# One program for mixer, routing and expert loop of a hybrid layer with 32 experts; routing goes tile by tile between the mix products

### What is the reference?

```python
h = h + gate_m * (merged @ w_mix_out)                      # "mix product", 512x1024 by 1024x1024
u = rms_norm(h, norm_ffn_w) * (1.0 + scale_f) + shift_f
logits = u @ w_router + b_router                           # 32 experts
top_vals, top_idx = lax.top_k(logits, 4)
probs = softmax(top_vals)                                  # the "shares"
# for each block of tokens of one expert e
hid = u[toks] @ w1[e] + b1[e]                              # w1[e] is 1024x2048, 8 MB
glu, lin = split(hid); glu = min(glu, 7); lin = clip(lin, -7, 7)
act = glu * sigmoid(1.702 * glu) * (lin + 1.0)
y[toks] += probs * (act @ w2[e] + b2[e])                   # w2[e] is 1024x1024, 4 MB
h = h + gate_f * y
out = rms_norm(h, norm_final_w)
```

### Which lines change?

The three programs ahead of the final sum become one. The mix product of tile 1 comes after the row sums that the second program began with. The logits of a tile, its count, its positions and its slot products are done tile by tile, between the halves of mix product 3 and after it. The slot products carry token numbers only (128 columns for 256). The spread of the token table still precedes block 0; ranks, extra list and the slot products and spread of the shares are issued within block 0, after its weight chunks 1, 4, 6 and 7. The stores of h2 and u2 move from the sync queue to the scalar queue. The loads of the second program's inputs and of the first chunks are issued in another order, some while the mixer still runs.

```diff
@@ TensorE
+                mix_product(pe, 0)
+                for r in range(4):
+                    if r % 2 == 0:
+                        pe.wait_ge(ada_done, KD * (r // 2 + 1))
+                    ...                                    # row sums, as before
+                mix_product(pe, 1)
+                pe.wait_ge(mix_read, 1)
+                mix_product(pe, 2)
+                turn(0)
+                pe.wait_ge(mix_read, 2)
+                mix_product(pe, 3, halves=(0,))
+                logits(0)
+                turn(1)
+                mix_product(pe, 3, halves=(1,), between=lambda k: count(0) if k == 4 else None)
+                logits(1)
+                turn(2)
+                slots(0)
+                logits(2)
+                count(1)
+                turn(3)
+                slots(1)
+                logits(3)
+                count(2)
+                slots(2)
+                count(3)
+                slots(3)
-                for j in range(16):
-                    pe.wait_ge(slot_ready, j + 1)
-                    pe.wait_ge(slot_row_ready, j + 1)
-                    pe.matmul(ps[:, 3, 0:2 * P], slot_row[:, j % 2, :], slot_col[:, j % 2].rearrange("p a n -> p (a n)"),
-                              start=(j == 0), stop=(j == 15)).then_inc(slot_used, 1)
+                pe.wait_ge(tab_ready, 2)
+                spread(0)
+                def shares():
+                    for j in range(TT * TOP):
+                        pe.wait_ge(slot_ready, TT * TOP + j + 1)
+                        pe.matmul(ps[:, 4, 0:P], slot_row[:, j, :], slot_col[:, j % TOP, :],
+                                  start=(j == 0), stop=(j == 15)).then_inc(slot_used, 1)
+                def spread_shares():
+                    pe.wait_ge(tab_ready, 3)
+                    spread(1).then_inc(spread_done, 1)
+                first_block = {1: ranks, 4: extras, 6: shares, 7: spread_shares}
                 ...
                         w1_chunk(b, k, c % RAWS)
+                        if b == 0 and k in first_block:
+                            first_block[k]()
                     turn_rows(b + 1, landed(b + 1))
                     if b >= 1:
+                        if b == 1:
+                            pe.wait_ge(bt_ready, 2)
@@ VectorE
+                def columns(t, a, used):
+                    for j in range(TOP * t, TOP * (t + 1)):
+                        if t >= 1 or used:
+                            dve.wait_ge(slot_used, used + j - TOP + 1)
+                        dve.tensor_scalar(slot_col[:, j % TOP, :], iota, qcol[:, j:j + 1], vv[:, a, j:j + 1],
+                                          ALU.is_equal, ALU.mult).then_inc(slot_ready, 1)
+                join(0)
+                normed(0)
+                join(1)
+                normed(1)
+                join(2)
+                normed(2)
+                top(0)
+                put(0)
+                join(3)
+                top(1)
+                normed(3)
+                put(1)
+                top(2)
+                put(2)
+                top(3)
+                put(3)
                 ...
+                dve.wait_ge(pexp, 1)                       # after the block table, ahead of block 0's clamp
+                ...
+                for t in range(TT):
+                    columns(t, 1, 4 * TT)
+                dve.wait_ge(slot_used, 8 * TT)
+                dve.tensor_copy(tab[:, 1, :], ps[:, 4, 0:P]).then_inc(tab_ready, 1)
+                dve.wait_ge(spread_done, 2)
+                dve.tensor_copy(wgt4[:].rearrange("p g n -> p (g n)"), ps[:, 3, :]).then_inc(bt_ready, 1)
@@ GpSimd
+                for t in range(TT):                        # after the bias subtractions and the memsets
+                    pool.wait_ge(columns_ready, t + 1)
+                    for j in range(TOP * t, TOP * (t + 1)):
+                        pool.tensor_scalar(slot_row[:, j, :], iota, pos[:, j:j + 1], None,
+                                           ALU.is_equal).then_inc(slot_row_ready, 1)
+                pool.wait_ge(tab_ready, 1)
+                for s in range(2):
+                    pool.wait_ge(stored_u[s], 16 * TT // 2)
+                gather(0)
@@ SyncE (loads)
+                for n in (2, 3):                           # once the last large product of the mixer is done
+                    load_chunk(sp, n, 0)
+                ...
+                for n in (0, 1):                           # once the mixer's weights are split
+                    load_chunk(sp, n, 0)
+                ...
+                sp.wait_ge(mix_done, TT)
+                for n in (6, 7):
+                    load_chunk(sp, n, 0)
+                for n in (8, 9, 12):
+                    load_chunk(sp, n, 1)
+                sp.wait_ge(row_ready_v, 1)
+                sp.wait_ge(bias_ready, 2)
+                for n in (4, 5):
+                    load_chunk(sp, n, 0)
+                sp.wait_ge(u2_ready, TT)
+                for n in (10, 13, 14, 15):
+                    load_chunk(sp, n, 1)
+                sp.wait_ge(slot_used, 4 * TT)
+                sp.wait_ge(counted, TT + 1)
+                load_chunk(sp, 11, 1)
```

More of the change, by code:

```diff
@@ L597, in layer_kernel, with mix_product @@
         mix_done = sem("mix_done")
-        def mix_product(pe, t):
-            for n in range(2):
+        def mix_product(pe, t, halves=(0, 1), between=None):
+            for n in halves:
                 pairs = []
@@ L613, in mix_product @@
                 mm = exact3(pe, ps[:, 4 + 2 * (t % 2) + n, :], pairs, wait_k)
-            mm.then_inc(mix_done, 1)
+            if halves[-1] == 1:
+                mm.then_inc(mix_done, 1)
+        bias_in = sem("bias_in")
+        hs_zero = sem("hs_zero")
+        bias_hi = sem("bias_hi")
+        bias_mid = sem("bias_mid")
+        bias_ready = sem("bias_ready")
+        raw_in = [sem(f"raw_in{s}") for s in range(RAWS)]
+        x_used = sem("x_used")
+        sequence = plan()
+        chunks = [(0, "w1", j) for j in range(8)]
@@ new lines, in layer_kernel, with raw_slot, weights @@
+        for b in range(1, NSTATIC):
+            chunks += [(b, "w1", j) for j in range(8)] + [(b - 1, "w2", j) for j in range(4)]
+        place = {item: n for n, item in enumerate(chunks)}
+        def raw_slot(slot):
+            return raw_a[:, slot, :] if slot < 12 else raw_b[:, slot - 12, :]
+        def weights(eng, slot, expert, part, j):
+            one = bass.ds(expert, 1)
+            if part == "w1":
+                src = w1[0, one, j * P:(j + 1) * P, :].rearrange("e p n -> p (e n)")
+                dst = raw_slot(slot)
+            else:
+                src = w2[0, one, 2 * j * P:2 * (j + 1) * P, :].rearrange("e (k p) n -> p (e k) n", p=P)
+                dst = raw_slot(slot).rearrange("p (k n) -> p k n", k=2)
+            eng.dma_start(dst, src).then_inc(raw_in[slot], 16)
@@ new lines, in load_chunk @@
+        def load_chunk(eng, n, expert):
+            if n >= RAWS:
+                eng.wait_ge(x_used, n - RAWS + 1)
+            weights(eng, n % RAWS, expert, *chunks[n][1:])
+        row_sum = sem("row_sum")
+        row_ready_a = sem("row_ready_a")
+        row_ready_v = sem("row_ready_v")
+        wf_in = sem("wf_in")
+        wr_in = sem("wr_in")
+        xt_in = [sem(f"xt_in{s}") for s in range(2)]
+        mix_read = sem("mix_read")
+        h2_ready = sem("h2_ready")
+        h2_sq = sem("h2_sq")
@@ new lines, in layer_kernel @@
+        stored_h = [sem(f"stored_h{s}") for s in range(2)]
+        stored_u = [sem(f"stored_u{s}") for s in range(2)]
+        gathered = [sem(f"gathered{s}") for s in range(2)]
+        gathered_5 = sem("gathered_5")
+        hs_turned = sem("hs_turned")
+        hsT_ready = sem("hsT_ready")
+        sel_ready = sem("sel_ready")
+        tok_ready = sem("tok_ready")
+        tok5_ready = sem("tok5_ready")
+        row_ready = sem("row_ready")
+        wcol_ready = sem("wcol_ready")
+        glu_ready = sem("glu_ready")
@@ new lines, in layer_kernel @@
+        sig_ready = sem("sig_ready")
+        hid_read = sem("hid_read")
+        gs_ready = sem("gs_ready")
+        act_ready = sem("act_ready")
+        a_turned = sem("a_turned")
+        aT_ready = sem("aT_ready")
+        y_ready = sem("y_ready")
+        scattered = [sem(f"scattered{s}") for s in range(2)]
+        spread_done = sem("spread_done")
+        spread_read = sem("spread_read")
+        over_ready = sem("over_ready")
+        over_sum = sem("over_sum")
+        list_ready = sem("list_ready")
@@ new lines, in layer_kernel, with known @@
+        list_sum = sem("list_sum")
+        bt_ready = sem("bt_ready")
+        h_in_in = sem("h_in_in")
+        y4 = y_d.rearrange("t (q n) -> (t q) n", q=4)
+        LAST = NSTATIC - 1
+        C0 = len(chunks)
+        assert C0 % RAWS == 0
+        quarters = [g for _, g in sequence] + [LOOP_G]
+        FIVE = quarters.index(5)
```

(220 more changed lines are left out.)

833 lines of the change are left out of this document (270 added, 563 removed).

### What did one profiled run look like?

One profiled execution on the slowest core, in us unless ns is written; L12 is line 12 of the kernel. 1 busy time (PEld: TensorE's weight loads), 2 busy tenths in 40 slices (PEclk: granted clock), 3 DMA queues, 4 the chain that ended last, 5 costly groups with the idle time before them and its releaser, 6 DMA issues. The chain is left out here.

```text
span 1673.8 us, 33120 instructions
## 1 busy us (share of the span) xinstructions
PE 1462.0 (87%) x14411; PEld 758.3 (45%) x14411; DVE 476.9 (28%) x660; ACT 287.4 (17%) x333; POOL 329.8 (20%) x387
## 2 busy tenths in 40 slices
PE   2898888998877699999999999998988988999750
PEld 1787777887665234343343343342332333333220
DVE  5426678263444311111111010111111011011007
ACT  2436432435141100000000000000000000000001
POOL 0302211755133111112111111110111111111112
PEclk8799999999987799999999999999999999999985
DMA  8221121646258699999999999999999999999955
GB/s 328 101 101 51 51 79 64 223 165 245 85 215 326 238 387 407 404 374 383 397 406 395 410 395 408 406 399 408 405 397 408 401 399 403 400 410 414 403 196 238
DMA packets 107401, 515.74 MB, mean 308 GB/s; under 512 B 12385, under 2 KB 12589, under 8 KB 69787
## 3 DMA queue, kind: packets, MB, share of 16 engines
q1 hardware_dynamic: 99010, 495.23, 75.2%
q0 software_dynamic: 7616, 17.33, 3.1%
q10 hardware_dynamic: 634, 1.12, 0.2%
HBM read 501.70 MB, written 17.69 MB: 310 GB/s over the span
## 5 line engine op out<-in xcount | busy, mean ns | idle before, releaser
L1881 PE MATMUL ps<-raw_a,hsT 128*32 128x512 f32 x4192 | 467.6, 595 | 32.8 <-DMA raw_a<-in_w 32.5
L1881 PEld LDWEIGHTS ps<-raw_a,hsT 128*32 128x32 f32 x4192 | 123.8, 110 | 362.3 <-issue 272.1
L1905 PE MATMUL ps<-raw_a,aT 128*32 128x256 f32 x4224 | 237.1, 381 | 5.2 <-DMA raw_a<-in_w 4.8
L1763 DVE TENSOR_SCALAR glu<-ps 128x768 f32<-128x768 f32 (+3 forms) x33 | 28.4, 861 | 674.4 <-PE ps L1881 674.4
L1905 PEld LDWEIGHTS ps<-raw_a,aT 128*32 128x32 f32 x4224 | 127.3, 110 | 105.7 <-DMA raw_a<-in_w 12.7
L1881 PE MATMUL ps<-raw_b,hsT 128*32 128x512 f32 x1376 | 152.1, 593 | 5.0 <-DMA raw_b<-in_w 5.0
L1600 POOL DMA_INDIRECT expert_rows<-y_out,cur_row x87 | 86.7, 997 | 301.7 <-DVE y_out L1785 250.7
L1680 ACT ACTIVATE sig<-glu 128x768 f32<-128x768 f32 (+3 forms) x33 | 25.3, 766 | 683.8 <-DVE glu L1763 683.8
L993 PE MATMUL ps<-uT_hi,w_hi 128*128 128x512 f32 x288 | 118.4, 411 | 6.2 <-PEq L382 6.2
L1566 POOL COPY cur_tok<-tabI 128x1 uint32 (+1 forms) x32 | 10.6, 332 | 533.1 <-PE ps L1849 506.7
L995 PE MATMUL ps<-uT_hi,w_lo 128*128 128x512 f32 x288 | 114.8, 399 | 0.0
(11 more groups left out here) (304 smaller groups left out, 1484.1 us busy)
## 6 DMA issues: line engine op xcount, KB each, us to landing
raw_a<-in_w SPq DMA_DIRECT2D x304, 1024.0 KB, 21.7
raw_b<-in_w SPq DMA_DIRECT2D x92, 1024.0 KB, 21.9
stage<-in_w_in SPq DMA_DIRECT2D x22, 1024.0 KB, 5.5
stage<-in_w_ada SPq DMA_DIRECT2D x16, 1024.0 KB, 4.9
ada_in<-in_w_ada SPq DMA_DIRECT2D x8, 1024.0 KB, 18.7
y_in<-expert_rows SPq DMA_DIRECT2D x4, 2048.0 KB, 14.5
stage<-in_w_mix_out SPq DMA_DIRECT2D x4, 1024.0 KB, 5.1
x_in<-in_x SPq DMA_DIRECT2D x4, 512.0 KB, 6.8
```

Of the source, the lines that this page charges most:

```text
L1763: dve.tensor_scalar(glu[:, 0:g, :], ps[:, 0:g, 0:256], LIMIT, None, ALU.min).then_inc(glu_ready, 1)
L1881: mm = pe.matmul(ps[Q * j:Q * (j + 1), q, :].rearrange("p (h n) -> p h n", h=2), hsT[:, (k * g + q) * Q:(k * g + q + 1) * Q], w[:, :, 256 ...
L1905: mm = pe.matmul(y_place(b, q, j), aT[:, c * g + q, Q * k:Q * (k + 1)], raw_slot(slot)[:, c * D + 256 * j:c * D + 256 * (j + 1)], start=False,
```

### How long did it take before?

| what | value |
|---|---|
| time, median of 3 | 1676.97 us |
| profiled execution | 1675.54 us |
| its span | 1673.8 us |
| PE busy | 1462.0 us (87%) |
| DVE, ACT, POOL busy | 476.9, 287.4, 329.8 us |
| queue q1 (loads and stores) | 75.2% of 16 engines' span |
| granted TensorE clock, mean | 0.95 |

### Faster or slower?

New time over old: 0.9928, so faster.

| | before | after |
|---|---|---|
| time, median | 1676.97 us | 1664.94 us (1663.23 to 1665.83, 4 runs) |
| ratio to before | | 0.9928, 95% interval 0.9911 to 0.9946 |
| span of the profiled execution | 1673.8 us | 1662.2 us |
| block 0's first weight product | 557.37 us | 538.15 us |
| token table read from PSUM | 538.11 us | 524.57 us |

The kernel is 12 us faster, 0.7%. The forecast was 1648 us with a range of 1634 to 1660, so the direction was right and the size was not. The last large product of the mixer, ahead of all mix products, already starts 1.0 us earlier than before (411.93 us against 412.96); that much of each difference of times may be no effect of the change.

A forecast was written before the change was run, and what follows sets the result against it. Nothing was taken to be at its limit between mix products and block 0, and TensorE to pace the loop's early blocks. Savings of 8, 10 and 17 (35) less 6 make 29 us, so about 1648 us, range 1634 to 1660.

The forecast's parts named there:

- that part was to save 27 us: Ahead of the token table's reading: 17 us saved before the slot products and 10 us over them.
- Between mix products and block 0 nothing is at its limit, and block 0's end reaches the kernel's end nearly whole: Before the expert loop: all sixteen weight slots stay full until block 0 multiplies; TensorE paces early blocks, so ending block 0 sooner pays.
- Before the last tile's slot products, 17 us: Ahead of 524.37 us: programs no longer meet at 451 us, routing of tiles 0 to 2 hides behind mix products; 17 saved.
- Over the slot products, 10 us: From 524.37 to 538.11 us: twelve of sixteen slot products move ahead of the last tile's routing; 10 of 14 us saved.
- From the table to block 0, 8 us: From 538.11 to 557.37 us: spread, ranks and extra list leave the path, gather and turning stay; 19 us becomes 11.
- Lists and shares inside block 0 cost 6 us: Within block 0: shares need sixteen products after the block table; 6 us lost.
- The other side, over 30 us lost in block 0 by a stalled loading and a half clock: In block 0: late list chain delays block 2's loading and shares over 30 us; ends at 1681 us; slower has chance 0.04.
- the two reasons given: For the 6 us lost in block 0: TensorE waits, and TensorE issues more.

### Why the forecast had the direction and missed the size

**Main cause.** The change took 12 us, because TensorE finishes block 0 of the expert loop with its first weight matrix 12.7 us earlier (it turns block 1's rows at 566.03 us against 578.70). The forecast was 29 us. The shortfall lies almost wholly ahead of the token table, the list of the token in each slot: that part was to save 27 us and saved 13.5 (the table is read at 524.57 us instead of 538.11). The last mix product ends 9.4 us earlier, but the routing that was to hide behind the mix products runs after it. From the end of that product (485.4 us) to the last tile's slot products it takes 36.6 us. The kernel before took 29.5 us from there to its first slot products; there, too, only tile 0's logits came ahead of it, and TensorE turned tile 1 right behind it:

```profile
494.83 1.03 PE L1398 MATMUL ps<-const,u 128*128 128x128 f32 x8
```

Two things lengthen the chain after the change:

- *GpSimd's bias subtractions stand in the middle of the routing.* They run at 483.8 to 489.9 us and block two small VectorE operations for 4.00 and 2.05 us. Behind them GpSimd delivers the slot rows at 493.00 us, which TensorE awaits for 5.12 us. With ScalarE's second rounding of the biases moved into an idle stretch, so that the same subtractions run at 468.6 to 475.8 us, the kernel took 1655.37 us: 9.6 us less. In its trace the table came 5.3 us and block 0 6.0 us sooner after the start of the row sums; the mixer also ended 1.2 us earlier there, which the edit does not explain.
- *The count of a tile stands behind the next tile's logits on TensorE.* VectorE waits for it (5.8 us for tile 2) and only then takes the top 4 of the next tile, for which TensorE waits in turn. With the counts of tiles 1 and 2 moved ahead of the logits, on top of the early biases, the kernel took 1651.72 us, another 3.7 us less, and the table came 4.6 us sooner.

Together they bring the table 9.9 us sooner in the traces, of the 13.5 missing ahead of it; by the medians of the kernel they are 13.2 us, of which about 1 us is drift between the two groups of runs.

**Point by point.**

- *Between mix products and block 0 nothing is at its limit, and block 0's end reaches the kernel's end nearly whole.* Right: 12.7 us at block 0's end became 11.6 us of span. With the biases early, 8.0 us more at that place became 8.2 us of span.
- *Before the last tile's slot products, 17 us.* This is the step that failed: they start at 522.04 us, 2.3 us before the 524.37 at which slot products started in the kernel before. The forecast took the routing of tiles 0 to 2 as hidden behind mix products. Only tile 0's logits and count were; tile 1's logits start at 485.76 us, when mix product 3 has just ended, and the slot products of all four tiles come later. Besides that count and the turning of tile 1 the change hid nothing that the kernel before had not hidden. The forecast did name the wait for GpSimd with the bias subtraction in front, and that wait came; it gave it no price of its own, and it left out the waits of VectorE for the counts. That VectorE would be blocked as well was not foreseen either, but at tile 0 it was GpSimd's own queue that ended last, by 2.9 us (493.00 against 490.06 us), so no run shows what the block alone costs.
- *Over the slot products, 10 us.* Right: from the start of the products that remain last to the table it takes 2.5 us instead of 13.7, 11.2 saved.
- *From the table to block 0, 8 us.* Measured 5.7 us (19.3 us became 13.6). What ended last was the landing of the gather, the load of the rows of block 0's tokens: 2 MB of h2 are loaded beside it, and with these loads moved behind four more weight chunks TensorE waited 4.52 us for the gather instead of 7.79, and the kernel took 1660.56 us.
- *Lists and shares inside block 0 cost 6 us.* Right in size: block 0's end comes 27.9 us after its first weight product instead of 21.3. Of the two reasons given one held: the added products take 4.8 us among the weight products and 1.0 us behind them, but TensorE never waited for them. The remaining 0.7 us fits the half clock at which block 0 now starts. With all of it put back ahead of block 0 the kernel took 1669.79 us, so having it inside is worth 4.9 us net.
- *The other side, over 30 us lost in block 0 by a stalled loading and a half clock.* It didn't come: TensorE never waited for a list in block 0, and the clock was full again within its first two chunks of weights (0.50 at 536 to 540 us, 0.96 at 540 to 544).

**What VectorE waited for.** The operation of 4.00 us reads two SBUF tensors of four elements a partition. With the biases early the same shows with a large one: VectorE's sum of h and x took 3.34 us instead of 1.23 while a subtraction ran on GpSimd, and GpSimd's next one, 2.12 us long after the change, took 3.12. The Trainium skill, "SBUF — State Buffer", section "SBUF: two separate sides", says that a VectorE operation with two SBUF inputs and a GpSimd operation that reads SBUF exclude each other for a whole instruction; both traces agree, with the numbers just given. Reading mix product 3, with one input in PSUM, took 1.21 us with GpSimd busy beside it.

**What stays open.** How much of the rest is the half clock, and why it falls. It is not the wait of 5.12 us alone: with that wait gone, by the early biases, the next logits were as slow. Eleven filling products in the wait kept the clock at 0.91 of full on average at 496 to 500 us, and the kernel took 1664.48 us, which can't be told from 1664.94; but the clock then fell anyway. With early biases, counts first and h2 later all together the kernel took 1653.01 us: the earlier gather met weight chunks that were still landing, and waited 7.23 us. In that trace one tile's logits happened to run at full clock, and the table came 2.8 us sooner than with early biases and counts first alone, with the same work ahead of it; so the half clock costs some microseconds there. In the order of loads tried here, about 1652 us is where the edits end.

### What carries over to other kernels?

When work is cut into tiles to overlap, follow each tile through every engine's queue, and ask first which of its steps still stand behind the work that was to hide them. Look at what each engine has in front of a step (here the bias subtractions ahead of the slot rows), and lay the timelines of VectorE and GpSimd over each other: small VectorE operations with two SBUF inputs beside long GpSimd ones that read SBUF are held up. In a chain that goes from TensorE to VectorE and back for every tile, issue what the other engine waits for (the count) ahead of what only keeps the engine busy (the next logits). And a gather whose landing starts a stage shouldn't share the DMA engines with loads that have time: here 2 MB beside it cost 3.3 us of waiting. Check what it will meet when it comes earlier.

### What did the hardware show that was not expected?

- A VectorE operation of 0.16 us took 4.00 us and ended with the GpSimd operation beside it (487.87 and 487.85 us). One of 1.23 us that began 1.9 us into a subtraction took 3.34. So the smallest operation can lose the most.
- TensorE stayed at 1.2 GHz (granted 0.50) through the whole of 500 to 510 us, although 9.34 of those 10 us count as busy; the products there are 32 and 128 columns wide. With biases early and counts first it was busy for all of 492 to 508 us and stayed at 0.50. The same order of work had tile 3's logits at 3.62 us in one profile and 1.97 in another, so in such a stretch the clock is also a matter of the run. The Trainium skill, "TensorE: Matmul & The Clock Gate", section "What's actually happening", calls the throttled state the default that activity releases. At the start of block 0 the trace agrees: the clock was 0.50 at 536 to 540 us, 0.96 at 540 to 544 and 1.00 behind them, with TensorE busy from 535.4 us on. In the 16 us from 492 to 508 us it does not, and there the measurement decides.
- The gathers of blocks 0 and 1 landed 5.1 to 5.7 us after their issue with one weight chunk beside them, and 8.3 to 9.3 us after it with h2's 2 MB or with several chunks beside them. TensorE waited 4.5 us in the one case and, where it had no other work, 6.6 to 7.8 us in the others.
